# A hybrid decoder block with a mixture of experts: buffers of the normalised rows, the order of their stores, and how the first work item is selected

### Which function is being tuned?

```python
x = x + gate1 * hybrid_mixer(h, ...)            # ends with merged @ w_o
h = modulate(rms_norm(x, norm2_w), shift2, scale2)
logits = h @ w_router + b_router                # 512 x 32
top_vals, top_idx = lax.top_k(logits, 4); top_w = softmax(top_vals)
# for each expert e, for the tokens tok that chose it:
hid = clamped_swiglu(h[tok] @ w_gate_up[e] + b_gate_up[e])   # 1024 x 2048 weights
out = (hid @ w_down[e] + b_down[e]) * top_w                  # 1024 x 1024 weights
x = rms_norm(x + gate2 * segment_sum(out, tok), final_norm_w)
```

### What was edited?

The normalised rows get four buffers, in the memory of `hT`, so no block waits for another's store. All four stores are issued before the last two gate/up chunks and the eight `down` chunks of expert 0. The ranks are computed with one matmul left after the last mask. The first item's tokens (expert 0, ranks below 96) are selected from the ranks directly, ahead of the slot tables. The softmax weights and the per-token slot numbers come after the selection of item 1. The reads of the item counts move behind the first item's work on each engine, and the first refill no longer reads its expert number.

```diff
-        h2 = yT[:, 8:12, :]....rearrange("p (t d) -> p t d", t=2)
+        h2 = hT[:, :, :]....rearrange("p (t d) -> p t d", t=TT)
 # SyncE
             for t in range(TT):
                 sp.wait_ge(h2_ok, 2 * (t + 1))
-                sp.dma_start(h_rows[ch(t), :], h2[:, t % 2, :]).then_inc(hrow_out[t % 2], 16)
-                if t == 0:
-                    sp.wait_ge(o_pe, 2 * TT)
-                    for k in range(6, KT):
-                        load_gu(0, k)
-                    for k in range(KT):
-                        load_dn(0, k)
+                sp.dma_start(h_rows[ch(t), :], h2[:, t, :]).then_inc(hrow_out, 16)
+            sp.wait_ge(o_pe, 2 * TT)
+            for k in range(6, KT):
+                load_gu(0, k)
+            for k in range(KT):
+                load_dn(0, k)
...
-            sp.wait_ge(tab_ok, 5)
-            items = sp.value_load(...); final = ...; before_final = ...
-            refill_gu(1)
+            refill_gu(1, 1)
+            sp.wait_ge(tab_ok, 5)
+            final = sp.value_load(...); before_final = ...
 # GpSimd
-            pool.wait_ge(tab_ok, 5)
-            items = pool.value_load(...)
-            for s in range(2):
-                pool.wait_ge(hrow_out[s], 32)
+            pool.wait_ge(hrow_out, 16 * TT)
             pool.wait_ge(side_out, 16 * SIDE)
             gather(0, first=True)
+            pool.wait_ge(tab_ok, 5)
+            items = pool.value_load(...)
 # ScalarE: wait for tab_ok and value loads moved from ahead of tokens_in(0) to behind hidden_in(0)
 # VectorE
             def second_norm(t):
                 dve.wait_ge(rstd_ok, t + 2)
-                if t >= 2:
-                    dve.wait_ge(hrow_out[t % 2], 16)
-                    dve.wait_ge(h2T_pe, t - 1)
...
-            dve.wait_ge(exw_ok, TT)
-            link(V.reciprocal(esum[:, :], esum[:, :]))
-            for t in range(TT):
-                link(V.tensor_scalar(tw[:, t, :], ew[:, t, :], esum[:, t:t + 1], None, ALU.mult))
             dve.wait_ge(rank_pe, 1)
             dve.wait_ge(mask_ok, TT)
+            ranks = ps[:, 3, 0:TT * NE].rearrange("p (t n) -> p t n", t=TT)
+            link(V.scalar_tensor_tensor(rel[:, :], ranks[:, :, 0], 1.0, mask[:, :, 0], ALU.add, ALU.mult))
+            V.tensor_scalar(rel[:, :], rel[:, :], -1.0, None, ALU.add).then_inc(sel_ok, 1)
+            dve.wait_ge(sel_ok, 1)
+            for t in range(TT):
+                V.tensor_scalar(sel[:, t, :], io96[:, :], rel[:, t:t + 1], None, ALU.is_equal).then_inc(sel_ok, 1)
+            dve.wait_ge(tok_pe, 1)
+            V.tensor_copy(tok[0:SLOTS, :], ps[0:SLOTS, 7, 500:501]).then_inc(tok_ok, 1)
+            dve.wait_ge(rank_pe, 2)
             ...                                   # the slot tables, without the per-token slots
-            select(0, 0, first=True)
             select(1, 1)
+            for t in range(TT):                   # the per-token slots, slotki, then_inc(tab_ok, 1)
+                ...
+            dve.wait_ge(exw_ok, TT)
+            ...                                   # reciprocal and softmax weights
+            dve.wait_ge(tab_ok, 4)
+            items = dve.value_load(...); final = ...
+            dve.wait_ge(hrow_out, 16 * TT)
             swiglu(0, first=True)
 # TensorE
-            for t in range(TT + 1):
-                o = ps[:, 2, t * NE:(t + 1) * NE]
-                pe.wait_ge(mask_ok, min(t + 1, TT))
-                for j in range(min(t, TT)):
-                    last = T.matmul(o, ones[:, :], mask[:, j, :], start=(j == 0), stop=(t == TT and j == TT - 1))
-                if t < TT:
-                    T.matmul(o, before[:, :], mask[:, t, :], start=(t == 0), stop=True)
+            for t in range(TT):
+                for j in range(t):
+                    if t == 3 or j == t - 1:
+                        pe.wait_ge(mask_ok, j + 1)
+                    T.matmul(rank(t), ones[:, :], mask[:, j, :], start=(j == 0), stop=False)
+                if t == TT - 1:
+                    for j in range(t):
+                        T.matmul(ps[:, 4, 0:NE], ones[:, :], mask[:, j, :], start=(j == 0), stop=False)
+                pe.wait_ge(mask_ok, t + 1)
+                last = T.matmul(rank(t), before[:, :], mask[:, t, :], start=(t == 0), stop=True)
             last.then_inc(rank_pe, 1)
-            pe.wait_ge(tab_ok, 5)
-            items = pe.value_load(...); final = ...
+            T.matmul(ps[:, 4, 0:NE], ones[:, :], mask[:, TT - 1, :], start=False, stop=True).then_inc(rank_pe, 1)
...
             hidden(0)
+            pe.wait_ge(tab_ok, 5)
+            items = pe.value_load(...); final = ...
             item(1, first=True)
```

More of the change, by code:

```diff
@@ L146, in build @@
         x2 = yT[:, 0:8, :].rearrange("p a b -> p (a b)").rearrange("p (t d) -> p t d", t=TT)
-        h2 = yT[:, 8:12, :].rearrange("p a b -> p (a b)").rearrange("p (t d) -> p t d", t=2)
+        h2 = hT[:, :, :].rearrange("p a b -> p (a b)").rearrange("p (t d) -> p t d", t=TT)
         h2T = yT[:, 12:16, :].rearrange("p a b -> p (a b)").rearrange("p (t k n) -> p t k n", t=2, k=KT)
@@ L276, in build @@
         acopy_ok = sem('acopy_ok')
-        hrow_out = [sem(f"hrow_out{i}") for i in range(2)]
+        hrow_out = sem("hrow_out")
         gu_in = [sem(f"gu_in{k}") for k in range(KT)]
@@ L464, in _, with refill_gu @@
                 sp.wait_ge(h2_ok, 2 * (t + 1))
-                sp.dma_start(h_rows[ch(t), :], h2[:, t % 2, :]).then_inc(hrow_out[t % 2], 16)
-                if t == 0:
-                    sp.wait_ge(o_pe, 2 * TT)
-                    for k in range(6, KT):
-                        load_gu(0, k)
-                    for k in range(KT):
-                        load_dn(0, k)
+                sp.dma_start(h_rows[ch(t), :], h2[:, t, :]).then_inc(hrow_out, 16)
[4 more added lines that the diff above has]
+                load_dn(0, k)
             sp.wait_ge(x2_ok, 4 * TT)
             sp.dma_start(fn, final_norm_w.partition_broadcast(P)).then_inc(fn_in, 16)
-            sp.wait_ge(tab_ok, 5)
[L476 to L481, removed]
+            def refill_gu(i, e):
                 for k in range(KT):
@@ L494, in refill_dn @@
                 load_bdn(e)
-            refill_gu(1)
+            refill_gu(1, 1)
+            sp.wait_ge(tab_ok, 5)
+            final = sp.value_load(ntot[0:1, 1:2], min_val=NE - 1, max_val=MAXI - 1)
+            before_final = sp.value_load(ntot[0:1, 2:3], min_val=NE - 2, max_val=MAXI - 2)
             with sp.Fori(1, final) as i:
-                refill_gu(i + 1)
+                refill_gu(i + 1, sp.value_load(eid[0:1, bass.ds(i + 1, 1)], min_val=0, max_val=NE - 1))
                 refill_dn(i, i - 1)
@@ L575, in _ @@
                 rstd_of(t, 1, D, EPS, sq_ok, TT + t + 1, rms_ok, t + 2, rstd_ok)
-            pool.wait_ge(tab_ok, 5)
-            items = pool.value_load(ntot[0:1, 0:1], min_val=NE, max_val=MAXI)
             def gather(i, first=False):
@@ L586, in gather @@
                     bass.IndirectOffsetOnAxis(ap=tok[0:SLOTS, :].bitcast(U32), axis=0)).then_inc(xg_in, 16)
-            for s in range(2):
-                pool.wait_ge(hrow_out[s], 32)
+            pool.wait_ge(hrow_out, 16 * TT)
             pool.wait_ge(side_out, 16 * SIDE)
             gather(0, first=True)
+            pool.wait_ge(tab_ok, 5)
+            items = pool.value_load(ntot[0:1, 0:1], min_val=NE, max_val=MAXI)
             with pool.Fori(1, items + 1) as i:
@@ L817, in _ @@
                                      accum_out=esum[:, t:t + 1]).then_inc(exw_ok, 1)
-            act.wait_ge(tab_ok, 5)
-            items = act.value_load(ntot[0:1, 0:1], min_val=NE, max_val=MAXI)
-            final = act.value_load(ntot[0:1, 1:2], min_val=NE - 1, max_val=MAXI - 1)
             def rows_out(i):
@@ L855, in _ @@
             hidden_in(0, first=True)
+            act.wait_ge(tab_ok, 5)
+            items = act.value_load(ntot[0:1, 0:1], min_val=NE, max_val=MAXI)
+            final = act.value_load(ntot[0:1, 1:2], min_val=NE - 1, max_val=MAXI - 1)
             with act.Fori(1, items) as i:
@@ L1166, in second_norm @@
                 dve.wait_ge(rstd_ok, t + 2)
-                if t >= 2:
-                    dve.wait_ge(hrow_out[t % 2], 16)
-                    dve.wait_ge(h2T_pe, t - 1)
-                V.scalar_tensor_tensor(h2[:, t % 2, :], x2[:, t, :], rstd[:, t:t + 1], a2row, ALU.mult, ALU.mult).then_inc(h2_ok, 1)
+                V.scalar_tensor_tensor(h2[:, t, :], x2[:, t, :], rstd[:, t:t + 1], a2row, ALU.mult, ALU.mult).then_inc(h2_ok, 1)
                 dve.wait_ge(h2_ok, 2 * t + 1)
-                V.tensor_tensor(h2[:, t % 2, :], h2[:, t % 2, :], s2row, ALU.add).then_inc(h2_ok, 1)
+                V.tensor_tensor(h2[:, t, :], h2[:, t, :], s2row, ALU.add).then_inc(h2_ok, 1)
             for t in range(TT):
@@ L1207, in _ @@
                 V.tensor_reduce(mask[:, t, :], oh[:, t].rearrange("p k e -> p e k"), AX.X, ALU.add).then_inc(mask_ok, 1)
-            dve.wait_ge(exw_ok, TT)
```

(48 more changed lines are left out.)

### Where does the old version spend its time?

How to read it: one execution, slowest core, us unless ns; L and a number is a source line. 1 busy time by engine, 2 the same in 40 slices (tenths; PEclk the granted TensorE clock), 3 DMA queues, 4 the chain that set the end, 5 groups by cost and what they waited for, 6 DMA issues and landing times.

```text
span 2330.6 us, 44261 instructions
## 1 busy us (share of the span) xinstructions
PE 2096.1 (90%) x16968; PEld 1012.1 (43%) x16968; DVE 811.0 (35%) x1839; ACT 267.0 (11%) x584; POOL 139.0 (6%) x203
## 2 busy tenths in 40 slices
PE   4999999999969999994999999999999999999980
PEld 3455565555543444453344444443443434434430
DVE  0277777688753000124221222221221221212215
ACT  2112211121122000010100100010000100001000
POOL 0001111111110000010000000000000000000003
PEclk8899999999979999985999999999999999999995
DMA  9173332332231232442899999999999999999984
GB/s 296 37 232 109 119 106 64 109 122 93 77 107 52 81 81 63 156 190 88 317 385 374 392 389 381 390 375 380 392 374 384 385 380 393 376 382 393 377 307 180
DMA packets 236813, 576.25 MB, mean 247 GB/s; under 512 B 20616, under 2 KB 152744, under 8 KB 201960
## 3 DMA queue, kind: packets, MB, share of 16 engines
q1 hardware_dynamic: 214688, 540.70, 63.9%
q0 software_dynamic: 6112, 21.76, 3.1%
q10 hardware_dynamic: 15975, 13.30, 1.7%
HBM read 550.17 MB, written 25.51 MB: 247 GB/s over the span
## 4 chain that ended last, share of the span: by engine, by line
PE 49%; SPq 25%; DVE 9%; issue 9%; DMA 5%; ACT 1%; POOL 1%; DVEq 0%; ACTq 0%; POOLq 0%
PE ps L1350 27%; SPq L444 13%; PE ps L1630 11%; PE ps L1651 6%; SPq L440 5%; DMA ring<-in_w_gate_up_dram 4%; SPq L449 3%; SPq L454 2%; DVE c L982 2%; PE ps L1457 1%; SPq L311 1%; DMA h_rows<-yT 1%; POOL ring L601 1%; DVE ring L959 1%; DMA ring<-in_w_ada_dram 1%
## 5 line engine op out<-in xcount | busy, mean ns | idle before, releaser
L1630 PE MATMUL ps<-ring,hT 128*32 128x512 f32 x6336 | 702.2, 596 | 40.0 <-DMA ring<-in_w_gate_up_dram 39.0
L1350 PE MATMUL ps<-hT,ring 128*128 128x512 f32 x1024 | 448.8, 597 | 0.0
L1630 PEld LDWEIGHTS ps<-ring,hT 128*32 128x32 f32 x6336 | 198.4, 110 | 491.7 <-issue 402.5
L1651 PE MATMUL ps<-ring,seg 128*32 128x256 f32 x6336 | 350.3, 381 | 3.5 <-ACT seg L849 3.5
L1350 PEld LDWEIGHTS ps<-hT,ring 128*128 128x128 f32 x1024 | 194.8, 192 | 236.9 <-issue 236.2
L1651 PEld LDWEIGHTS ps<-ring,seg 128*32 128x32 f32 x6336 | 202.6, 110 | 139.2 <-ACT seg L849 3.8
L1272 DVE TENSOR_TENSOR hT<-ps,bgu 128x512 f32<-128x512 f32 x99 | 68.0, 687 | 373.5 <-PE ps L1630 373.5
L982 DVE SCALAR_TENSOR_TENSOR c<-ring,pcur,c 128x512 f32<-128x512 f32 x232 | 155.5, 743 | 0.0
L832 ACT ACTIVATE mm<-hT 128x256 f32<-128x256 f32 x99 | 45.0, 455 | 765.8 <-DVE hT L1274 765.8
L1264 DVE CAST tok<-ps 96x1 int32<-96x1 f32 x34 | 5.2, 154 | 341.7 <-PE ps L1350 341.7
L1350 PE MATMUL ps<-ring,hT 128*128 128x256 f32 x512 | 111.8, 379 | 0.0
(11 more groups left out here) (233 smaller groups left out, 1407.6 us busy)
## 6 DMA issues: line engine op xcount, KB each, us to landing
ring<-in_w_gate_up_dram SPq DMA_DIRECT2D x264, 1024.0 KB, 19.8
ring<-in_w_down_dram SPq DMA_DIRECT2D x264, 512.0 KB
ring<-in_w_ada_dram SPq DMA_DIRECT2D x24, 1024.0 KB, 8.7
ring<-in_w_in_dram SPq DMA_DIRECT2D x48, 512.0 KB, 4.7
ring<-in_w_in_dram SPq DMA_DIRECT2D x16, 1024.0 KB, 5.4
item_rows<-zs ACTq DMA_DIRECT2D x132, 96.0 KB
bgu<-in_b_gate_up_dram SPq DMA_DIRECT2D x132, 64.0 KB
ring<-decay_rows SPq DMA_DIRECT2D x8, 1024.0 KB, 7.1
```

The source lines that it names most:

```text
L1350: last = T.matmul(out_, lhs(k), rhs(k), start=(k == 0), stop=(k == n - 1))
L1630: last = T.matmul(ps[j * GT:(j + 1) * GT, g, :], xT[:, k, g * GT:(g + 1) * GT], gu[:, k, j * GUW:(j + 1) * GUW], start=(k == 0), stop=(k = ...
L1651: last = T.matmul(ps[j * GT:(j + 1) * GT, 3 + g // 2, (g % 2) * DW:(g % 2 + 1) * DW], hidT[:, k % 2, g, k // 2, :], dn[:, k, j * DW:(j + 1 ...
```

### How fast was the old version?

| | us |
|---|---|
| median of three runs | 2331.72 (2326.83 to 2338.08) |
| profiled execution, its own time | 2332.39 |
| its span in the profile | 2330.6 |
| TensorE busy (matmul) | 2096.1 (90%) |
| VectorE busy | 811.0 (35%) |
| granted TensorE clock, mean | 0.957 |

### What was predicted before the run?

A serial chain from the last normalised block to the first expert product bounds the kernel, then the weight stream. The 6.7 us idle time and the shorter path to token numbers give 20 us, net about 19.5: 2312 us, range 2304 to 2319.

### Faster or slower?

The kernel now needs 0.64% less time.

The changed kernel takes 2318.26 us (median of 8 runs, 2305.72 to 2329.98), the kernel before 2332.40 us beside it (8 runs, 2326.83 to 2340.13). The ratio is 0.9936, with a 95% interval of 0.9917 to 0.9955. By the medians that is 14.1 us, by the ratio 15 us, with a range of 10 to 19. The profiled execution is the fastest of the first eight: 2305.72 us, span 2303.9. It alone would show 27 us, so the places in the trace tell more than the spans.

What follows compares the result with a forecast made beforehand.

Steps and rivals of the forecast that it cites:

- the forecast of the start: First expert product, at 1093.08 us before: comes earlier by about 19.5 us net, nearly all of it reaching the end.
- Waiting for a store is worth 6.7 us, not 17: VectorE's 17.09 us store wait before the last block: only TensorE's idle time, 1048.90 to 1055.61, is won, 6.7 us.
- The rest comes from going around the tables: Fourth logits to token numbers: 22.7 us before, then about 6.2 plus some 3 us; token numbers near 1065, 20 us earlier.
- Thirteen rank products in about 6.2 us: TensorE after the fourth logits: 13 rank products left at 0.48 us each, about 6.2 us, covering the last mask.
- The last weights, issued some 7 us later, land by about 1055 us, in time: Last weight loads, now behind the stores: issued some 7 us later, they land by about 1055, in time.
- A read of the counts costs TensorE up to 1.5 us ahead of item 1: Item count reads on TensorE's queue before item 1: a cost of up to 1.5 us against the gain.
- The second gather stays hidden: Second gather, after the change: it comes later but should stay hidden; no size given.
- The strongest way to no gain, a stream that binds earlier or flows 2% slower, at 2334 us: Weight stream, second half: falls behind TensorE earlier or flows 2% slower, costing about 22 us; within 0.5% had 0.08.

### Why was the prediction right?

The forecast was 2312 us with a range of 2304 to 2319; the median is 2318.26 us, inside it. The main cause of the measured outcome is that the chain from the last residual block to the first expert product became 21.1 us shorter (62.5 to 41.4 us in the traces), and that a start that early reaches the end. With the down-weight refills halved, so that the weight stream limits no item, the changed kernel took 17.8 us less than the kernel before (2269.91 against 2287.74 us), and the lead was nearly the same at the first item (18.3 us) and at the last (17.9 us).

The mechanism was right; the size was somewhat high, and the median lies near the upper end of the range. The forecast counted on 19.5 us; the medians show 14.1, and all runs together 15.6 us with a standard error of 2.0. The lead at the first item's transposes of the hidden rows was 19.1 us in the traces with whole refills and 18.3 us with halved ones, so the forecast of the start was about right. What is missing behind it lies in the experts' stage, where the time of one kernel varies by 13 to 24 us between runs. Whether the weight stream takes some 2 us of the lead back there (17.8 us without its limit, 15.6 with it) is open.

- *Waiting for a store is worth 6.7 us, not 17.* Right. VectorE could not normalise the last block until the store of the second block, whose buffer it needed, landed 17.09 us after its issue. TensorE had the router work of earlier blocks to do in that time, so only the idle 6.7 us at the fourth block's transposes counted. Moving the buffers and stores alone gave 6.0 us by the medians and 7.0 along the chain. The wait came from the order in the queue: the store stood behind 6 MB of weights. The order cost more than the 17.09 us show: the rows of that store were ready at 1020.77, but SyncE issued it at 1035.84, after it had waited for the output product and issued the ten weight loads. The four stores landed after a median of 10.0 us from issue before and 2.8 us after. The Trainium skill bears on this in "DMA: Bandwidth & Descriptors", "Queues, rings and completion order": on each DMA engine the descriptors of a queue are consumed in ring order. The trace agrees with that here, with the 17.09 us beside it.
- *The rest comes from going around the tables.* Right, and the larger part. From the end of the ranks to the selecting operations it took 13.65 us before (1068.94 to 1082.59), for some 40 small table operations in sequence and a read of the counts, and 0.40 us after (1062.65 to 1063.05). From the end of the fourth logits to the token numbers the forecast had some 9.2 us instead of 22.7; it took 8.5 (1057.07 to 1065.57). The selection with the shorter ranks, the old buffers and store order kept, gave 14.8 us, about 1 us of it from the ranks. The tables now end at 1074.62, some 12 us before TensorE needs the second item's selection at 1086.81.
- *Thirteen rank products in about 6.2 us.* 5.6 us: 0.43 us each, not 0.48. The count was right, and that they outlast the last mask.
- *The last weights, issued some 7 us later, land by about 1055 us, in time.* In time, but later than forecast: they were issued 9.2 us later (1039.78 against 1030.62), and the stream stopped at about 1059 us, 15 us before the first expert product.
- *A read of the counts costs TensorE up to 1.5 us ahead of item 1.* Mis-sized: item 1 starts 0.11 us after the hidden rows' transposes (1105.67 to 1105.78). All of the read that does not hide behind those transposes lies within that 0.11 us.
- *The second gather stays hidden.* Right: its rows let TensorE start at 1099.66 after 1.57 us of idle time, still 4.5 us before the hidden rows of item 0 are ready.
- *The strongest way to no gain, a stream that binds earlier or flows 2% slower, at 2334 us.* It did not come: 35.5 and 35.8 us an item in two traces of the changed kernel, against 35.9 before. Its seat was well chosen, though. The stream's pace carries the scatter: with halved refills the runs lie within 4 us, with whole ones up to 24 us apart.

What the forecast did not have is the granted clock. From about 1038 to 1079 us it stood at 0.50, the lower of its two levels (1.2 GHz), so a block's logits took 3.62 us instead of the 1.97 us of the first block at 2.4 GHz. Before the change part of this hid beside the wait for the store; afterwards TensorE is the chain there, and every slow block counts. In the changed kernel with halved refills the clock fell a little earlier, the first logits took 3.02 us, and the first product came 1.6 us later (43.0 against 41.4 us after the residual).

And of the two things that freed the last normalised block, one would have done: with two buffers again and only the stores moved ahead of the weights, the chain was 41.5 us and the kernel with halved refills took 2267.53 us, against 2269.91 with four buffers (on another chip). The four buffers by themselves, with the stores left behind the weights, were not tried.

### What carries over to other kernels?

A wait in the chain is worth only what the next engine would not have spent anyway: look at where that engine last stood idle, and book that, not the wait. A small result that the next stage needs (here the first item's tokens) should be computed directly from its earliest inputs, and the general tables built while the stage already runs. Where a transfer stage sets the pace later on and scatters by 10 us, cut its bytes in both kernels alike and compare those: 18 us could be measured to a microsecond or two that way.

### What was not expected of the hardware?

In the changed kernel TensorE was busy 17.32 of 20 us between 1040 and 1060 us with small transposes and products, and from 1053.44 to 1063.04 its rows follow each other without a pause. The granted clock stayed at 0.50 (1.2 GHz) all through. It rose to 2.4 GHz only at about 1079 us, some 5 us into the expert products that begin at 1073.65. At the lower level the sixteen matmul records of a block's logits took 3.62 us, where those of the first block had taken 1.97 us at the upper one.

A DMA share near 1 did not mean a full stream. With whole refills it reads 1.02 at 382 to 389 GB/s, and TensorE waits; with halved refills, in the changed kernel,

```profile
1500.00:1700.00 200.00, 199.90 (x2417) 1.00 0.97 347
```

it still reads 0.97, at 347 GB/s, though TensorE is busy 199.90 of 200 us and never waits for the weights.
